# A decoder step with RWKV, attention and two SwiGLU blocks: where the merge's inputs are rounded, which stores a barrier waits for, and which banks an opening pair uses

### What is the reference?

```python
for l in range(2):
    x = x + 0.5 * swiglu(rms_norm(x, ffn1_norm[l]), ...)
    xin, gb, gc, z, q, k, v, gates = split(rms_norm(x, mix_norm[l]) @ w_in[l])
    y_a = short_conv(xin, gb, gc, ...)          # 512 channels
    y_b = rwkv7_mix(z, ...)                     # recurrence, 8 heads of 64
    y_c = attend(q, k, v, ...)                  # differential attention
    g_a, g_b, g_c = split(sigmoid(gates))
    merged = g_a*(y_a @ w_branch_a) + g_b*(y_b @ w_branch_b) + g_c*(y_c @ w_branch_c)
    x = x + merged @ w_out[l]
    x = x + 0.5 * swiglu(rms_norm(x, ffn2_norm[l]), ...)
y = rms_norm(x, final_norm)
```

### What does the change do?

- The hi and lo pieces of inputs a and c of the merge (`y_hi`, `y_lo` of branches 0 and 2; of c only the hi piece) are made inside the last of the four passes of the recurrence; the tiles get addresses of their own. Input b, and the lo pieces of c, stay in the merge.
- The recurrence's last three stores count on a new semaphore, `late`; the merge waits for it before it rounds b. The merge's gate tiles are loaded from the queue of SyncE, behind the third and fourth weight blocks. The weight block's rounding comes ahead of the table load.
- An opening pair writes D[1] and D[0] instead of E[1] and D[0]; the second pair no longer waits for the first one's gate tile; the statistic is summed between B11 and B12; VectorE makes the tile of D[0] before that of D[1]. The merge swaps its two banks.

```diff
 def plain_pair(self, pe, p, given):
-        E, D = core.E[1], core.D[0]
-        banks = ((E, "B11", 0), (D, "B12", 0), (E, "B21", 4), (D, "B22", 4))
+        left, right = core.D[1], core.D[0]
+        banks = ((left, "B11", 0), (right, "B12", 0), (left, "B21", 4), (right, "B22", 4))
         for n, (out, name, c0) in enumerate(banks):
-            if name == "B12" and self.before is not None:
-                pe.wait_ge(V.sem, V.at(self.before))
-            if name == "B21":
+            if n < 2 and self.before is not None:
+                pe.wait_ge(V.sem, V.at(self.before[n]))
+            if n == 1:
                 core.stat_pe(pe, tag, V, self.Q)
 def turn(self, pe, p, before):
-        pe.wait_ge(V.sem, V.at(f"g2_{p - 1 if second else p - 2}"))
+        if not second:
+            pe.wait_ge(V.sem, V.at(f"g2_{p - 2}"))
 def plain_dve(...):          # after the two stat_dve
+        for q in range(3 if carried else 0, 4 if carried else 1):
+            core.sums_lo(dve, q, self.A, V, tag)
         ahead()
         self.open_pair(dve, p + 1)
-        (wait usedB21, rstd1; g2; sums_lo with ahead(); wait usedB22; c12)
+        ahead()
+        (wait usedB22, rstd1; c12; sums_lo(1..3) unless carried; g2)
 Merge.sync:
             self.weights.send(sp, self.sends[n])
+            for c in {2: (0,), 3: (1, 2)}.get(n, ()):
+                self.gates_for(sp, c)
 Merge.scalar_first:
-        for c in range(3):
-            self.gates_for(act, c)
+        for _ in range(2):
+            self.weights.high(act)
+        for i in range(CB):
+            if i == 0:
+                act.wait_ge(self.core.late, 48 * (self.l + 1))
+            self.A.did(act.activation(self.y_hi[1][:, i, :], self.y[:, CB + i, :], ACT.Copy), f"yhi{CB + i}")
         act.preload_act_table_set("sigmoid_and_others")
-        (high, then round y for b = 0 and 1)
 recurrence, sync:
-                sp.wait_ge(store, 64 * CB + 64)
+                sp.wait_ge(store, 64 * CB + 32)
 recurrence, ACT, after yt of window w:
+                        if 3 <= w < 3 + CB and p == CB - 1:
+                            for b in (0, 2):
+                                c = b * CB + w - 3
+                                A.did(act.activation(y_hi[b][:, w - 3, :], y[:, c, :], ACT.Copy), f"yhi{c}")
 recurrence, DVE, window w:
+                        if w >= 4 and p == CB - 1:
+                            rest_a(w - 4)
```

More of the change, by code:

```diff
@@ L454, in plain_act @@
         ahead()
+        if carried:
+            core.sums_hi(act, 3, self.A, self.G, tag)
         core.stat_act(act, tag, self.A, self.Q)
@@ L458, in plain_act @@
         ahead()
[L459 to L464, removed]
+        if not carried:
+            core.sums_hi(act, 0, self.A, self.G, tag)
+            core.sums_hi(act, 1, self.A, self.G, tag)
+        ahead()
+        if not carried:
+            core.sums_hi(act, 2, self.A, self.G, tag)
+            core.sums_hi(act, 3, self.A, self.G, tag)
     def plain_dve(self, dve, carried, gate, up, scaled):
@@ L476, in plain_dve @@
         core.stat_dve(dve, tag, None, self.A, V, self.Q, 1)
+        for q in range(3 if carried else 0, 4 if carried else 1):
+            core.sums_lo(dve, q, self.A, V, tag)
         ahead()
         self.open_pair(dve, p + 1)
-        dve.wait_ge(self.Q.sem, self.Q.at(f"usedB21_{p}"))
+        ahead()
+        dve.wait_ge(self.Q.sem, self.Q.at(f"usedB22_{p}"))
         dve.wait_ge(V.sem, V.at(f"{tag}rstd1"))
[L481 to L488, removed]
         if scaled:
@@ L492, in plain_dve @@
             V.did(dve.tensor_copy(two(up), core.D[0][:, :, 0:NH]), f"c12_{p}")
+        for q in range(1, 1 if carried else 4):
+            core.sums_lo(dve, q, self.A, V, tag)
+        V.did(dve.tensor_tensor(two(gate), core.D[1][:, :, 0:NH], two(core.rstd[:]), ALU.mult), f"g2_{p}")
     def copy_s1(self, act, p):
@@ L565, in __init__ @@
         self.sends = len(weights.loads)
-        self.after = f"ev{tag}1_{KD - 1}"
+        self.after = (f"ev{tag}1_{KD - 2}", f"ev{tag}1_{KD - 1}")
     def down(self, h, j, b):
@@ L908, in __init__ @@
         self.sends.append(len(weights.loads))
-        self.after = f"evm{KD - 2}"
+        self.after = (f"evm{KD - 2}", f"evm{KD - 1}")
         self.tag = "merge"
@@ L936, in tensor @@
             b = n % 3
-            r = slice(b * CB, (b + 1) * CB)
             if n >= 2:
                 pe.wait_ge(V.sem, V.at(f"evb{n - 2}"))
-            self.products(pe, f"br{n}", self.y_hi[:, r, :], self.y_lo[:, r, :], core.D[n % 2], True, True,
-                          (lambda i, b=b: pe.wait_ge(V.sem, V.at(f"ylo{b * CB + i}"))) if n < 3 else None)
+            self.products(pe, f"br{n}", self.y_hi[b], self.y_lo[b], core.D[1 - n % 2], True, True,
+                          (lambda i, b=b: pe.wait_ge(V.sem, V.at(f"ylo{b * CB + i}"))) if n in (1, 2) else None)
         for j in range(KD):
@@ L945, in tensor @@
                 r = slice(4 * b, 4 * b + 4)
-                self.products(pe, f"out{j}_{b}", self.m_hi[:, r, :], self.m_lo[:, r, :], core.D[j % 2], b == 0, b == 1,
+                self.products(pe, f"out{j}_{b}", self.m_hi[:, r, :], self.m_lo[b], core.D[1 - j % 2], b == 0, b == 1,
                               (lambda i, b=b: pe.wait_ge(V.sem, V.at(f"mlo{4 * b + i}"))) if j == 0 else None)
@@ L951, in scalar @@
         ahead = lambda: self.weights.high(act)
-        def round_y(b):
-            for c in range(b * CB, (b + 1) * CB):
-                A.did(act.activation(self.y_hi[:, c, :], self.y[:, c, :], ACT.Copy), f"yhi{c}")
         def open_gates(c):
@@ L962, in scalar @@
             ahead()
-            if n == 0:
-                round_y(2)
             if n % 3 == 2:
@@ L994, in scalar_first, with rest_y @@
     def scalar_first(self, act):
-        for c in range(3):
-            self.gates_for(act, c)
-        act.preload_act_table_set("sigmoid_and_others")
[L998 to L1007, removed]
+        for _ in range(2):
[4 more added lines that the diff above has]
+            self.A.did(act.activation(self.y_hi[1][:, i, :], self.y[:, CB + i, :], ACT.Copy), f"yhi{CB + i}")
+        act.preload_act_table_set("sigmoid_and_others")
+    def rest_y(self, dve, b, i):
+        if b == 1:
+            dve.wait_ge(self.A.sem, self.A.at(f"yhi{CB + i}"))
+        self.V.did(dve.tensor_tensor(self.y_lo[b][:, i, :], self.y[:, b * CB + i, :], self.y_hi[b][:, i, :].bitcast(F32),
+                                     ALU.subtract), f"ylo{b * CB + i}")
     def vector_first(self, dve):
+        self.weights.low(dve)
         self.V.did(dve.memset(self.core.acc[:], 0.0), f"{self.next_tag}zero")
-        for b in range(2):
-            self.weights.low(dve)
-            self.rest_y(dve, b)
+        self.weights.low(dve)
+        dve.wait_ge(self.core.late, 48 * (self.l + 1))
+        for b in (1, 2):
+            for i in range(CB):
+                self.rest_y(dve, b, i)
     def vector(self, dve, carried, follow):
@@ L1021, in gated @@
             c, b = divmod(n, 3)
-            out = core.D[n % 2][:, :, 0:NH]
+            out = core.D[1 - n % 2][:, :, 0:NH]
             dve.wait_ge(Q.sem, Q.at(f"usedbr{n}"))
@@ L1039, in rest @@
                 dve.wait_ge(A.sem, A.at(f"mhi{c}"))
-                V.did(dve.tensor_tensor(self.m_lo[:, c, :], self.acc[:], self.m_hi[:, c, :].bitcast(F32), ALU.subtract),
+                V.did(dve.tensor_tensor(self.m_lo[c // 4][:, c % 4, :], self.acc[:], self.m_hi[:, c, :].bitcast(F32), ALU.subtract),
                       f"mlo{c}")
@@ L1047, in add_out @@
             xs = two(core.x[:, ORDER[j], :])
-            V.did(dve.tensor_tensor(xs, core.D[j % 2][:, :, 0:NH], xs, ALU.add), f"evm{j}")
+            V.did(dve.tensor_tensor(xs, core.D[1 - j % 2][:, :, 0:NH], xs, ALU.add), f"evm{j}")
         for n in range(self.branches):
@@ L1054, in vector @@
                 rest(n - 1)
-            else:
-                self.rest_y(dve, 2)
         for j in range(KD):
@@ L1112, in __init__ @@
                  self.f_out, *self.f_stored, self.spilled, *self.gates_in, *self.block_in]
+        self.late = sem("late")
         nums = sorted(s.num for s in every)
@@ L1277, in fill_out, with fill_store, fill_queue @@
         dve.tensor_tensor(two(stage[k % 2][:]), self.D[1][:, :, 0:NH], two(self.rstd[:]), ALU.mult).then_inc(self.f_out, 1)
-    def fill_store(self, sp, k, stage, dst):
+    def fill_store(self, sp, k, stage, dst, late=False):
         sp.wait_ge(self.f_out, k + 1)
-        sp.dma_start(dst, stage[k % 2][:]).then_inc(self.f_stored[k % 2], 16)
-    def fill_queue(self, sp, l, first, units, stage):
+        sp.dma_start(dst, stage[k % 2][:]).then_inc(self.late if late else self.f_stored[k % 2], 16)
+    def fill_queue(self, sp, l, first, units, stage, late=False):
         src = lambda k: self.gate_tile(l, first + k)
@@ L1288, in fill_queue @@
                 self.fill_load(sp, k + 2, src(k + 2))
-            self.fill_store(sp, k, stage, self.gates_d[:, first + k, :])
```

(23 more changed lines are left out.)

### What did one profiled run look like?

The page is one execution under the profiler, slowest core; times in us unless marked ns, Lnnn a source line. Parts: engine busy times, 40 slices in busy tenths (PEclk is TensorE's granted clock), DMA queues, the critical chain, the costliest instruction groups (busy, mean ns, idle before and its releaser), DMA issues. The chain is left out here.

```text
span 3579.7 us, 78806 instructions
## 1 busy us (share of the span) xinstructions
PE 3373.9 (94%) x31594; PEld 3184.0 (89%) x31594; DVE 2386.7 (67%) x4004; ACT 1496.6 (42%) x2772; POOL 520.9 (15%) x672
## 2 busy tenths in 40 slices
PE   6999999888899989999999999988898998999999
PEld 6999998768878889999999999987697887999998
DVE  6949687644655567949687787865454554688593
ACT  5535443342333344525454454433313333455353
POOL 2101203300122202101110011061002221021010
PEclk9999999999999999999999999999999999999999
DMA  2323333383111152323223233335721112523232
GB/s 83 96 87 92 102 99 117 119 276 120 55 40 39 34 186 80 94 84 95 86 86 91 88 95 110 89 112 166 271 83 41 39 48 67 160 80 93 85 91 84
DMA packets 530514, 354.81 MB, mean 99 GB/s; under 512 B 38242, under 2 KB 479501, under 8 KB 529395
## 3 DMA queue, kind: packets, MB, share of 16 engines
q1 hardware_dynamic: 502688, 328.72, 30.0%
q10 hardware_dynamic: 27474, 21.22, 2.0%
HBM read 321.34 MB, written 28.51 MB: 98 GB/s over the span
## 5 line engine op out<-in xcount | busy, mean ns | idle before, releaser
L246 DVE TENSOR_TENSOR slot_lo<-block,slot_hi 128x512 fp32r<-128x512 f32 (+1 forms) x540 | 371.2, 688 | 272.1 <-ACT slot_hi L235 271.0
L235 ACT ACTIVATE slot_hi<-block 128x512 fp32r<-128x512 f32 (+1 forms) x540 | 333.7, 618 | 420.8 <-PE dense L595 257.5
L593 PE MATMUL dense<-ffn_a_hi,slot_hi 128*128 128x288 f32 x1408 | 416.8, 296 | 0.0
L594 PE MATMUL dense<-ffn_a_lo,slot_hi 128*128 128x288 f32 x1408 | 415.4, 295 | 0.0
L595 PE MATMUL dense<-ffn_a_hi,slot_lo 128*128 128x288 f32 x1408 | 414.0, 294 | 0.0
L235 ACT ACTIVATE slot_hi<-sum 128x512 fp32r<-128x512 f32 x318 | 201.1, 632 | 284.0 <-PE dense L377 154.0
L595 PEld LDWEIGHTS dense<-ffn_a_hi,slot_lo 128*128 128x128 f32 x1408 | 265.2, 188 | 0.0
L375 PE MATMUL extra<-h_hi,slot_hi 128*128 128x288 f32 x848 | 252.4, 298 | 12.7 <-DVE proj L481 2.9
L594 PEld LDWEIGHTS dense<-ffn_a_lo,slot_hi 128*128 128x128 f32 x1408 | 264.3, 188 | 0.0
L593 PEld LDWEIGHTS dense<-ffn_a_hi,slot_hi 128*128 128x128 f32 x1408 | 263.8, 187 | 0.0
L1265 PE MATMUL dense<-h_hi,whi 128*128 128x288 f32 x768 | 258.3, 336 | 3.4 <-DVE attn_vtok L1641 3.4
(11 more groups left out here) (458 smaller groups left out, 9497.1 us busy)
## 6 DMA issues: line engine op xcount, KB each, us to landing
block<-in_ffn_w_gate_dram SPq DMA_DIRECT2D x176, 256.0 KB, 3.3
raw<-in_w_in_dram SPq DMA_DIRECT2D x76, 512.0 KB, 3.9
page<-in_cache_v_dram SPq DMA_DIRECT2D x128, 256.0 KB, 5.5
block<-in_ffn_w_down_dram SPq DMA_DIRECT2D x96, 256.0 KB, 2.8
page<-in_cache_k_dram SPq DMA_DIRECT2D x96, 256.0 KB
block<-in_ffn_w_up_dram SPq DMA_DIRECT2D x88, 256.0 KB, 3.0
block<-in_w_in_dram SPq DMA_DIRECT2D x72, 256.0 KB, 3.2
merge_gate<-gates_scratch ACTq DMA_DIRECT2D x16, 864.0 KB, 5.4
```

The costliest lines, as they stand in the source:

```text
L235: self.A.did(act.activation(out, tile, ACT.Copy), f"hi{key}")
L246: self.V.did(dve.tensor_tensor(lo, tile, hi.bitcast(F32), ALU.subtract), f"lo{key}")
L593: pe.matmul(o, w_hi[:, c - lo, :], self.a_hi[:, c, t], start=(c == 0), stop=False)
L594: pe.matmul(o, w_hi[:, c - lo, :], self.a_lo[:, c, t], start=False, stop=False)
```

### How long did it take before?

| what | value |
|---|---|
| median of 3 runs | 3582.28 us |
| the profiled execution's own time; its span | 3581.48 us; 3579.7 us |
| TensorE (PE) busy | 3373.9 us, 94% |
| VectorE (DVE), ScalarE (ACT) busy | 67%, 42% |
| PE waits for the first lo piece of the merge's inputs (L1006) | 26.1 us, 2 times |
| PE waits for an opening pair's gate tile (L481) | 11.7 us, 6 times |
| of these, at the very first opening | 2.8 us, and 3.1 us more for the tile of L492 |

### What was expected?

TensorE was taken to bound the kernel at 94% busy; 8.5 us gained at the merge (14 less 5.6 in the recurrence) plus 2.5 us at the openings made 11 us, so 3571 us, 3562 to 3581 with 8 chances in 10.

### Did it help?

About level: a run takes 0.21% more time than it did.

The changed kernel took 3590.22 us (median of 15 runs, 3586.06 to 3592.87), the kernel before 3582.25 us (15 runs, 3575.75 to 3585.16): ratio 1.0021, interval 1.0014 to 1.0027. It is 8 us slower, where 11 us faster was forecast. The execution that was profiled took 3586.06 us, the fastest of its 15; its span is 3584.0 us, against 3579.7 us before.

What follows compares the result with a forecast made beforehand.

Steps and rivals of the forecast that it cites:

- The merge: Handover from recurrence to merge: 14 us gained over two layers, 5.6 us paid in the recurrence, net some 8.5 us.
- The gain a layer: At the merge's start: the third product waits only for the gate's sigmoid at about 1277, 7 us gained a layer.
- a barrier that no longer waits for the last stores: Barrier between recurrence and merge: without the last stores it should end some 1.5 us earlier.
- The first product: Merge, behind the barrier: one rounding and one subtraction, about 1.6 us in place of 5.6 us, so 4 us sooner.
- The price in the recurrence: Two added ScalarE roundings delay four windows by about 0.7 us each: 2.8 us a layer, 5.6 in all.
- The statistic's wait: Openings, where B12 stood: TensorE idles 3.1 us for the last squares behind a merge, about 2 us behind a feed-forward.
- The openings' sum: All six openings: two behind a merge lose 1 us each, three come out near even, the first saves 4.5; together 2.5 gained.
- the second pair's wait goes: Openings, second pair: its wait of 1.99 us, 11.7 us over six openings, disappears.
- a gain of 4.5 us at the first: Very first opening: no squares to wait for, saves up to 2.8 + 3.1 us, taken as 4.5.
- strongest other case: Late gates, windows over 1 us longer, low clock: merge gains 2 us, openings lose 10, 3590 us; any slowdown had chance 0.06.

### Why was the prediction wrong?

**What was forecast.** 3571 us: some 8.5 us gained where the recurrence hands over to the merge, some 2.5 us gained at the openings. Measured: 3590.22 us.

**The merge: right in sum, its parts off.** With the merge and recurrence parts alone the kernel took 3575.23 us against 3583.09 us: 7.9 us gained, 8.5 forecast. The gain a layer was taken as 7 us, of which 1.5 us for a barrier that no longer waits for the last stores, and measured 5.4 us at the first merge. The first product did come 4 us sooner behind the barrier; the barrier did not (SyncE passes it 6.3 us behind VectorE's last instruction of the recurrence, 6.4 us before): the last two weight loads held it, not the stores. The price in the recurrence was taken as 0.7 us a window and measured 0.34 us (3.12 against 2.78 us). The two roundings put ScalarE's next copy off by 0.67 us, but TensorE runs filler products in between and waited only 0.28 us for it.

**The statistic's wait: right.** That TensorE would stand in front of B12 until the last squares are summed, 3.1 us behind a merge and some 2 us elsewhere, came out at 12.6 us over five openings, the longest 3.1 us.

**The openings' sum: wrong, and this is the step that failed.** The forecast let this wait replace the old one at the second pair ("the second pair's wait goes"), and so came to a loss of 1 us at two openings, nothing at three and a gain of 4.5 us at the first. That took for granted that the root of the norm follows the statistic as closely as before. The change says otherwise, in a piece that the cut of the diff above leaves out and that the forecast did not price: in `plain_act` the rounding of the last sums (`sums_hi` of part 3) was moved ahead of the root (`stat_act`).

```diff
 def plain_act(self, act, carried, tables):
         ahead()
+        if carried:
+            core.sums_hi(act, 3, self.A, self.G, tag)
         core.stat_act(act, tag, self.A, self.Q)
```

ScalarE ran it in that order: it waited 3.72 us for GpSimd, which makes these sums until 1417.2 us at the opening behind the first merge, then rounded, then loaded the square root's table, and took the root 5.09 us behind the statistic's first matmul instead of 1.24 us. The two reciprocals (1.95 and 1.89 us), the pair's sums and the copy of D[0] all follow on VectorE, so the second pair waited again: 1.3 to 2.8 us at four openings and 0.9 at the fifth. The openings together grew from 139.8 to 149.6 us in the traces, and TensorE's idle time in them from 16.5 to 26.4 us, so idling accounts for all of it. At the five openings that are not the first, the forecast's loss of 2 us became 11 us; with the root put first it was 1 us. At the very first opening 1.5 us were gained and not 4.5: TensorE still waited 2.57 us for the tile of D[0], and 2.71 us more before the third product of the second pair, while VectorE made three lo pieces of the sums (3.89 us) ahead of the weight piece that this product needs. No run tried that order by itself.

**The outcome that was held for unlikely.** The forecast named 3590 us as its strongest other case (a merge's side that gains 2 us, as the gates land late and each window grows by over 1 us, and openings that lose 10 us to a lower clock). That number came out, but by luck: the merge's side gained 7.9 us, a window grew by 0.34 us, and the 9.8 us of the openings in the traces are idling.

**The main cause: the rounding of the last sums stands ahead of the square root on ScalarE.** Moving those two lines behind the root and its table load, and nothing else, took the changed kernel from 3590.22 to 3578.65 us: 11.6 us, more than the whole loss of 8 us. The place of the statistic is second to it, and its sign depends on it, as four kernels show that differ in these two things alone (us):

| | rounding ahead of the root | root first |
|---|---|---|
| statistic ahead of B12 | 3590.22 (the change) | 3578.65 |
| statistic behind B12 | 3594.95 | 3573.03 |

With the late root, having the statistic early helps by 4.7 us, though TensorE idles as long in both kernels' openings (26.4 and 26.0 us). With the statistic late this idling is one wait of 3.1 to 4.6 us at each second pair, and the matmuls behind it ran slower (granted clock 0.50 to 0.60 in the stretches of 3.6 to 4 us behind these five waits). With the root in its place, the early statistic costs 5.6 us: it stops TensorE for squares that aren't there, and in the traces' openings some 2.7 us of the 6.1 us between the two kernels are idling and the rest slower matmuls. What is left of the change to the openings then (the banks, the wait that was struck out, VectorE's order) is worth about 2 us by the runs (3573.03 against 3575.23 us with the old openings, the intervals overlap) and 5 us by the traces' openings (133.1 against 138.4 us). The banks were not tried by themselves.

The Trainium skill, "Perfetto Trace Analysis", section "Tensor Engine Instruction (MATMUL, LD_WEIGHTS)", says that the queues of ScalarE, VectorE and GpSimd are strictly first in, first out. The trace agrees: the root's input was in PSUM by about 1416.6 us, and the root started at 1419.73, behind the rounding and the table load.

**What stays open.** The runs put 15.0 us between the changed kernel and the one with the old openings; the traces' openings account for 11.2 us. The profiled execution of the changed kernel was its fastest, 4 us under the median, and the stretches of attention and recurrence between the openings differ from profile to profile by up to 6.5 us (1887.4 to 1893.9 us for the five kernels that share that code), so one trace each can't place the rest. The merges differ too: from the last update of the state to the next stage's first matmul, the changed kernel's trace is 4.8 and 5.0 us shorter than the kernel before, the traces of the four other kernels with the same merge only 2.7 to 4.1 us a layer, with up to 2.4 us of waits inside the merge that the changed kernel's trace does not have. So the 7.9 us of the merge's side stand on the runs; its own trace shows 3.4 us of them there. The changed kernel was timed beside a kernel before of 3582.25 us, the other four beside one of 3583.09 us, so differences between them are good to about 1 us.

### What carries over to other kernels?

When a producer is moved earlier, follow its consumer's engine in program order: what stands between the producer's wait and the consumer, and whom does that wait for? Here a single instruction that waits 3.7 us for GpSimd at an opening, put ahead of the root, undid an earlier statistic and cost 11.6 us over five openings. An in-order engine that feeds the critical path should take the critical instruction first and what waits for a slow engine after it. And before a wait is struck out at a barrier, look which of the waits ends last: here two loads issued behind the stores did, so giving up the stores' wait moved the barrier by 0.15 us. Last, in these traces TensorE's idling in two pieces cost less than as much idling in one piece, behind which the matmuls ran slower; no run tried that alone.

### What did the runs show of the hardware?

Two things. The first: VectorE's sum of the last squares, 128 x 576 and usually 0.75 us, took 1.36 us at the opening behind the first merge in the kernel before, and 1.35 us in the changed kernel, while GpSimd's sums ran beside it (changed kernel, VectorE and then GpSimd):

```profile
1413.15 1.35 DVE L1370 TENSOR_TENSOR norm_acc<-norm_acc,norm_sq 128x576 f32<-128x576 f32 x1
1414.42 1.28 DVE L246 TENSOR_TENSOR slot_lo<-block22a,slot_hi 128x512 fp32r<-128x512 f32 x1
```
```profile
1413.09 0.79 POOL L1334 TENSOR_TENSOR s_raw<-s_raw 128x288 f32<-128x288 f32 x1 [8.03 <-ACT s_raw L1327]
1413.96 1.19 POOL L1336 TENSOR_TENSOR s_raw<-s_raw 128x288 f32<-128x288 f32 x1
```

So the very instruction that the early statistic waits for is 0.6 us longer where it runs beside GpSimd's sums. The Trainium skill, "SBUF — State Buffer", section "SBUF: two separate sides", says that a VectorE instruction with two SBUF inputs and a GpSimd instruction that reads SBUF exclude each other on a shared pair of ports for a whole instruction; the lengths here agree, though no run took GpSimd's sums away.

The second: the clock behind an idle stretch is not a matter of that stretch's length alone. In the kernel before, 1.98 us of idle at the second pair (1419.69 to 1421.67) were followed by a mean granted clock of 0.65; in the changed kernel 2.14 us in front of the statistic (1809.80 to 1811.94) were followed by 1.00, and 3.07 us (1411.56 to 1414.63) by 0.55 (1.00 is the 2.4 GHz level, 0.5 the 1.2 GHz one). The plainest pair is in one kernel: the same 2.14 us in front of the statistic at 2209.32 were followed by 0.65 (2209.32 to 2212.50), with the granted clock at 1.00 while TensorE worked ahead of each of these idle stretches. The stretches behind the idle time, in the kernel before and then in the changed one (us; busy time and instructions of each engine; clock, DMA share, GB/s):

```profile
1421.68:1426.49 4.81, 4.81 (x24) 4.81 (x25) 4.37 (x6) 0.93 (x2) 0.00 (x0) 0.65 0.33 98
```
```profile
1414.64:1418.00 3.36, 3.36 (x11) 2.88 (x12) 1.06 (x1) 0.74 (x1) 2.43 (x3) 0.55 0.24 71
...
1811.94:1815.00 3.06, 3.06 (x20) 2.85 (x21) 1.05 (x1) 0.42 (x1) 2.45 (x3) 1.00 0.24 70
```
